# Hybrid decoder layer on 8 cores: two lent weight slots, x rows on ScalarE's queue, mixed rows transposed by DMA

## The chip, the cores and the metric

One Trainium2 chip, all 8 of its cores. The batch of 16 sequences is split, 2 sequences a core; the cores share nothing and run the same program. The metric is the device time in microseconds (us) of the slowest core.

## The reference, cut to what matters

One decoder layer over x of shape (16, 2048, 1024), float32:

```
h = x + W_out( concat[ NSA(8 query heads), Retention(4 heads) ] )    # both read rmsnorm(x) @ W_in
y = h + W_down( relu( rmsnorm(h) @ W_up )^2 )                        # 1024 -> 4096 -> 1024
```

NSA is attention in three branches (compressed blocks, a 256-wide window, the 8 best blocks of 64), each with a sigmoid gate a head; Retention is a chunkwise recurrence with a normalised output and a swish gate. Their outputs stand side by side in 1024 columns, the mixed row. W_out multiplies it, so the mixed rows (tokens on partitions) have to become features (channels on partitions) first: that turn is one of the things the change touches.

## The kernel before, in words

**Chunks and streams.** A core works through 8 chunks (n = 0 to 7) of 512 tokens, 4 row tiles (t) of 128 tokens each. For each chunk there are seven streams of steps: norm of x (x), projections (j), compression (c), values and gates (e), attention (a), retention (r), and the output and feed-forward stream (f). `plan_order` merges the streams of neighbouring chunks into one list of steps. It keeps a model of four engine clocks and of the DMA (`Clocks`), and takes next the open step with the least due time plus a penalty for a modelled stall of TensorE. Each engine then executes its own share of that one list, in order; every engine is in order, and an engine that waits holds back all that stands behind it on its queue. Transfers (`xl`, `wl`, `ws`, `csl`, `out`) are put into the same list when the modelled clock of TensorE has passed their due time.

**Weights.** 26 pieces of weight (1 MB each in bf16, one of 0.56 MB) are read through five slots `WS[0..4]`. Each piece is used once a chunk, 208 uses in all. A use is `wuse`, its end `wfree`; the k-th `wfree` lets load 5 + k begin in the slot that came free. In chunk 0 (for four pieces, B, C, CK and CV, in chunks 0 and 1) a piece comes from the float32 weights, with a cast, by a DMA that POOL issues (line 1757): 30 such loads. Then SP writes it to a bf16 copy in DRAM (`ws`, line 1876), and every later use is loaded from there by SP (line 1839). The first uses come in the order B, C, CK, A, CV, E, R, F of chunk 0, then B and C of chunk 1.

**SP's queue.** SP issues all other transfers, in the order of the list: x rows (`xl`, line 1861), weights from the copy, weights to the copy, cos and sin tables, the outputs. In front of each it waits for the semaphores of that transfer.

**x rows.** Two tiles `xr[0..1]` hold x rows, for the norm of chunk n + 1 (ScalarE line 1232, VectorE line 1447) and again for the residual of W_out (VectorE line 1726). Load u waits until use u - 2 was read. In the list, load 3 (row tile 2's slot) stands behind the norm of row tile 2, and so on.

**Mixed rows to features.** The steps `T m` of the f stream: 8 transposes on TensorE (line 902) into a PSUM bank of ring F, then a copy by ScalarE (line 1247) into one of two tiles `mT`, from which the 16 matmuls of `wout` (line 1165) read. The f stream of chunk n begins with them, behind the last `down` step (line 1198) of chunk n - 1.

**Gates of retention.** `rg` (ScalarE, line 1329) writes exp into one of two tiles `ge`, POOL adds 1 (line 1797), ScalarE takes Ln and Exp (1338, 1340), POOL multiplies with `xw` (1805). `xw` is one tile.

Of the names in the code below: `tok` holds the semaphore and count that a step reached, `ring` takes the next PSUM bank of a ring, `evac` is when a bank is free.

Of the kernel before, what the change touches and what calls it, by code (L numbers as in the profile page):

```python
# [15 lines left out]
CH = 512  # L16
# [109 lines left out]
NSLOT = 5  # L126
RING = {"S": (0, 3), "P": (3, 2), "F": (5, 3)}
# [115 lines left out]
def needs(st):  # L243
# [19 lines left out]
    if kind == "ret":  # L263
        s, p = st[2:]
        if s == 0 and p == 0:
            o += [("rot", n, j) for j in (7, 8, 9, 10)]
        if p == 2:
            o.append(("rv", n, s))
        if p == 6:
            o.append(("rg3", n, s))  # L270
            if n >= 1:
                o.append(("T", n - 1, "m", s))
    if kind == "T" and st[2] == "m":
        o += [("branch", n, 1, 3, "s"), ("ret", n, st[3], 6)]
# [6 lines left out]
    if n >= 1:  # L281
# [8 lines left out]
        if kind == "branch" and st[4] == "s":  # L290
            o.append(("T", n - 1, "m", 3))
# [15 lines left out]
class Clocks:  # L307


    def __init__(self):  # L310
# [3 lines left out]
        self.dma = 6.0  # L314
# [39 lines left out]
    def step(self, st):  # L354
        kind = st[0]
        n = st[1] if len(st) > 1 else None
        if kind == "wuse":
            key, n = st[1]
            proj = key in PROJ_KEYS
            begin = max(self.dma, self.get("free", self.uses - NSLOT))  # L360
            if n <= STORED_AT[key]:
                self.dma = begin + (3.5 if key == "B" else 6.0) + (0.0 if proj and n == 0 else 3.0)
# [5 lines left out]
        elif kind == "wfree":  # L368
            self.put(self.now["pe"] + 0.3, "free", self.frees)
            self.frees += 1  # L370
# [14 lines left out]
        elif kind == "T" and st[2] == "m":  # L385
            b, done = self.dense(0.45, self.get("mix", n), self.get("ret_out", n, st[3]))
            done = self.run("act", 1.05, done)
            self.put(done, *b)
            self.put(done, "feat", *st[1:])
# [184 lines left out]
def plan_order(NT):  # L574
# [32 lines left out]
    due = [(50.0, 0, ("xl", 0)), (50.0, 1, ("xl", 1))]  # L607
    free = ("load", "start", "init", "init2", "cs", "tail", "store", "wfree")
# [10 lines left out]
    def emit(st):  # L619
# [9 lines left out]
        if kind == "rot" and st[2] == 0:  # L629
            transfers(0.0, ("csl", st[1]))  # L630
        if kind == "wout" and st[1]:
# [17 lines left out]
        if kind == "wfree":  # L649
            transfer(max(clocks.now["pe"] + 0.3, stored.get(st[1], 0.0) + 10.0), ("wl", NSLOT + len(freed)))  # L650
            freed.append(st)
# [3 lines left out]
        if kind == "cs":  # L655
            transfer(clocks.get("roped", st[1] - 1, 10), ("csl", st[1]))
        if kind == "store":
# [39 lines left out]
def build(NB=2, NCH=NCH_FULL, consts=None):  # L697
# [20 lines left out]
    with ExitStack() as es:  # L718
        def sb(name, shape, dt=F32):
# [55 lines left out]
        mT = [sb(f"mT{i}", [128, 8, 128], BF16) for i in range(2)]  # L775
# [9 lines left out]
        ge = [sb(f"ge{i}", [128, CH], F32) for i in range(2)]  # L785
# [23 lines left out]
        WS = [sb(f"WS{i}", [128, 4096], BF16) for i in range(5)]  # L809
# [6 lines left out]
                 "lnw_in", "ident_in", "ws_sw0", "ws_sw1", "ws_sw2", "ws_sw3", "ws_sw4",  # L816
                 "ws_in0", "ws_in1", "ws_in2", "ws_in3", "ws_in4",
                 "ws_out0", "ws_out1", "ws_out2", "ws_out3", "ws_out4",
                 "pe_ln", "pe_proj", "pe_rope", "pe_cmp", "pe_score", "pe_pv", "pe_ret", "pe_wout", "pe_up", "pe_down",
                 "act_ln", "act_proj", "act_rope", "act_cmp", "act_exp", "act_mask", "act_ret", "act_mix", "act_up",  # L820
# [36 lines left out]
        slot_of = {i: i for i in range(NSLOT)}  # L857
        prev_of = {}
        next_of = {}
        loaded = NSLOT  # L860
        for st in plan:
            if st[0] == "wuse":
                assert item[st[1]] in slot_of
            if st[0] == "wfree" and loaded < len(keys):
                i = item[st[1]]
                slot_of[loaded] = slot_of[i]
                prev_of[loaded] = i
                next_of[i] = loaded
# [13 lines left out]
        def pe_program():  # L882
            for st in order():
# [6 lines left out]
                elif kind == "T":  # L890
                    _, n, what, t = st
                    b = ring("F")
                    if what == "m":
                        src = mrow[:, t, :]
                        pe.wait_ge(*tok["mix", n])
                        pe.wait_ge(*tok["ret_out", n, t])
                    else:
                        src = rows[rnum[n, what, t] % 2]
# [1049 lines left out]
```

## Time and profile before

| | us |
|---|---|
| median of 3 runs | 2078.39 (2078.31 to 2079.54) |
| the profiled execution, its own time | 2074.83 |
| its span, slowest core (core 3) | 2073.7 |
| spans of the other cores | 2065.3 to 2071.9 |

| engine | busy us | share of the span |
|---|---|---|
| PE (matmuls) | 1842.8 | 89% |
| DVE | 1118.9 | 54% |
| ACT | 1035.2 | 50% |
| POOL | 424.2 | 20% |

The mean granted TensorE clock of the cores is 0.964 to 0.969 of full speed. The two dies agree (medians 2069.9 and 2070.3 us). PE is TensorE's matmul side, DVE VectorE, ACT ScalarE, POOL GpSimd, SP the sync engine, whose queue shows as SPq. Busy shares leave out waiting and the issue of transfers; where an engine's share is high only in a part of the span, the stretches have to be read one by one.

### The profile page before, as it was taken

What the parts mean: (1) busy time and instruction counts of PE and PEld (TensorE: products, weight loads), DVE (VectorE), ACT (ScalarE), POOL (GpSimd) and SP (SyncE); (2) the same over time, 40 slices, a digit from 0 to 9 for tenths busy, and PEclk for the clock granted to TensorE, in tenths of its full rate; (3) what the DMA queues carried; (4) which work ended last, traced back from release to release, by engine and by line L of the source; (5) the groups of instructions that cost most, each with busy time, mean ns of one, the idle gap of its engine ahead of it and who ended that gap; (6) DMA issues with size and microseconds to landing.
All of it is one profiled execution on the core that took longest, in us unless ns stands there. A gap on an engine that the chain in (4) does not pass through costs nothing.

```text
span 2073.7 us, 44994 instructions; the slowest of 8 cores (2065.3 to 2073.7 us)
## 1 busy us (share of the span) xinstructions
PE 1842.8 (89%) x13776; PEld 985.1 (48%) x13776; DVE 1118.9 (54%) x2649; ACT 1035.2 (50%) x2113; POOL 424.2 (20%) x407
## 2 busy tenths in 40 slices
PE   4647877988899999999979998999989998999799
PEld 2234334544554455545545455444555455555344
DVE  5658734675747446473566657474566626342322
ACT  3446434636654557646544356445565465555211
POOL 2200041213012320113112230123112230221122
PEclk9968998999999999999999999999999999999999
DMA  9864586869242454324444353524543235222442
GB/s 200 170 158 103 136 182 173 184 166 258 83 169 82 151 166 156 137 77 146 165 152 144 109 176 129 180 82 164 175 150 126 102 126 181 82 103 103 162 143 101
DMA packets 50914, 298.21 MB, mean 144 GB/s; under 512 B 5952, under 2 KB 6784, under 8 KB 21888
## 3 DMA queue, kind: packets, MB, share of 16 engines
q1 hardware_dynamic: 45216, 263.96, 37.1%
q0 software_dynamic: 5472, 31.37, 9.4%
q8 instruction: 125, 2.05, 0.4%
q14 instruction: 101, 0.83, 0.1%
HBM read 283.11 MB, written 43.57 MB: 158 GB/s over the span
## 4 chain that ended last, share of the span: by engine, by line
PE 68%; DVE 12%; DMA 7%; issue 7%; ACT 4%; POOL 1%; DVEq 1%; SPq 0%; ACTq 0%; POOLq 0%
PE pb L1182 19%; PE pb L1198 19%; PE pb L1046 6%; PE pb L920 5%; PE pb L1165 5%; PE pb L975 4%; PE pb L1086 4%; DMA sb_xr<-x 3%; PE pb L902 1%; DMA sb_WS<-weights 1%; DMA wcache<-sb_WS 1%; ACT sb_PT L1358 1%; DMA sb_xh<-x 1%; DVE sb_rw L1472 1%; PE pb L1054 1%
## 5 line engine op out<-in xcount | busy, mean ns | idle before, releaser
L1358 ACT ACTIVATE sb_PT<-pb 128x512 bf16<-128x512 f32 (+2 forms) x832 | 438.4, 578 | 227.4 <-PE pb L1086 155.6
L1198 PE MATMUL pb<-sb_WS,sb_actT 128*128 128x512 bf16 x2048 | 475.6, 381 | 13.3 <-DVE sb_rw L1472 6.3
L1182 PE MATMUL pb<-sb_T8h,sb_WS 128*128 128x512 bf16 x2048 | 472.5, 382 | 12.6 <-DVE sb_T8h L1458 5.8
L1820 POOL TENSOR_TENSOR sb_actT<-sb_relu_t 128x512 bf16<-128x512 f32 x256 | 275.0, 1077 | 682.3 <-ACT sb_relu_t L1392 681.4
L1739 DVE TENSOR_TENSOR sb_xh<-sb_xh,pb 128x512 f32<-128x512 f32 x256 | 174.8, 685 | 340.1 <-PE pb L1198 339.2
L1182 PEld LDWEIGHTS pb<-sb_T8h,sb_WS 128*128 128x128 bf16 x2048 | 195.2, 98 | 234.1 <-issue 22.2
L1198 PEld LDWEIGHTS pb<-sb_WS,sb_actT 128*128 128x128 bf16 x2048 | 193.5, 98 | 229.3 <-issue 21.2
L1392 ACT ACTIVATE sb_relu_t<-pb 128x512 f32<-128x512 f32 x256 | 152.1, 599 | 285.4 <-PE pb L1182 269.2
L1046 PE MATMUL pb<-sb_QT,sb_ksT 128*128 128x512 bf16 (+3 forms) x640 | 206.7, 355 | 11.5 <-ACT sb_QT L1367 7.5
L920 PE MATMUL pb<-sb_T8x,sb_WS 128*128 128x512 bf16 x704 | 171.8, 388 | 16.0 <-DMA sb_WS<-weights 5.2
L1086 PEld LDWEIGHTS pb<-sb_vs_aug,sb_PT 128*128 128x128 bf16 x2176 | 128.8, 98 | 100.4 <-issue 34.7
L1086 PE MATMUL pb<-sb_vs_aug,sb_PT 128*128 128x65 bf16 x2176 | 160.9, 194 | 16.5 <-ACT sb_PT L1358 14.2
L975 PE MATMUL pb<-sb_WS,sb_T8x 128*128 128x512 bf16 x512 | 124.0, 389 | 8.8 <-DMA sb_WS<-weights 3.0
L1812 POOL CAST sb_state_bf<-sb_state 128x256 bf16<-128x256 f32 x32 | 12.7, 396 | 561.8 <-DVE sb_state L1684 548.9
L1165 PE MATMUL pb<-sb_WS,sb_mT 128*128 128x512 bf16 x512 | 120.2, 389 | 6.9 <-ACT sb_mT L1247 3.2
L902 PE MATMUL pb<-sb_early,sb_rows 128*128 128x128 bf16 x512 | 45.7, 242 | 89.4 <-DVE sb_rows L1447 80.0
L920 PEld LDWEIGHTS pb<-sb_T8x,sb_WS 128*128 128x128 bf16 x704 | 66.8, 99 | 96.7 <-issue 28.4
L1054 PE MATMUL pb<-sb_small,sb_early 128*128 128x128 bf16 x512 | 96.9, 223 | 0.0
L1607 DVE RECIPROCAL sb_rdi<-pb 128x4 f32<-128x4 f32 x128 | 22.6, 177 | 129.6 <-PE pb L1086 128.4
L1472 DVE TENSOR_TENSOR sb_rw<-pb,sb_sin 128x512 f32<-128x512 f32 x88 | 60.2, 684 | 56.2 <-PE pb L949 56.2
L902 PEld LDWEIGHTS pb<-sb_early,sb_rows 128*128 128x128 bf16 x512 | 36.5, 108 | 101.8 <-issue 97.3
L1797 POOL TENSOR_SCALAR sb_ge<-sb_ge 128x512 f32<-128x512 f32 x32 | 62.6, 1956 | 96.2 <-ACT sb_ge L1329 94.7
(162 smaller groups left out, 2504.6 us busy)
## 6 DMA issues: line engine op xcount, KB each, us to landing
sb_WS<-wcache SPq DMA_DIRECT2D x172, 1024.0 KB, 5.6
sb_WS<-weights POOLq DMA_DIRECT2D x28, 1024.0 KB, 15.3
sb_xr<-x SPq DMA_DIRECT2D x56, 512.0 KB, 4.5
wcache<-sb_WS SPq DMA_DIRECT2D x25, 1024.0 KB, 11.1
out<-sb_xh SPq DMA_DIRECT2D x32, 512.0 KB, 4.5
sb_WS<-wcache SPq DMA_DIRECT2D x6, 560.0 KB, 4.6
sb_xh<-x SPq DMA_DIRECT2D x4, 512.0 KB, 10.8
sb_cos<-c_cos SPq DMA_DIRECT2D x8, 256.0 KB, 5.7
```

The costliest lines, as they stand in the source:

```text
L920: mm = pe.matmul(bank[b], w[:, kc, TCOL[name]:TCOL[name] + 128], T8["x"][:, kc, :], start=kc == 0, stop=kc == 7, skip_group_check=True)
L975: mm = pe.matmul(bank[b], T8["x"][:, kc, t * 128:(t + 1) * 128], w[:, kc, :], start=kc == 0, stop=kc == 7, skip_group_check=True)
L1046: mm = pe.matmul(bank[b][:, col:col + hi - lo], kmat[:, g, at_ * 128:(at_ + 1) * 128], q[:, lo:hi], start=i == 0, stop=stage == "c", skip_ ...
L1054: mm = pe.matmul(bank[b][:, c0:c0 + 128], ident, tri[:, 0, :], start=False, stop=True, skip_group_check=True)
L1086: mm = pe.matmul(o3[:, qs, :], pt[:, c0:c0 + 128], v, start=opening, stop=last, skip_group_check=True)
L1165: mm = pe.matmul(bank[b], mT[t % 2][:, kc, :], w[:, kc, :], start=kc == 0, stop=kc == 7, skip_group_check=True)
L1182: mm = pe.matmul(bank[b], w[:, kc, fs * 128:(fs + 1) * 128], T8["h"][:, kc, :], start=kc == 0, stop=kc == 7, skip_group_check=True)
L1198: mm = pe.matmul(bank[b], actT[:, i, t * 128:(t + 1) * 128], w[:, i, :], start=i == 0, stop=i == 7, skip_group_check=True)
L1358: act.activation(PT[slot][:, lo:hi], bank[b][:, lo:hi], AF.Exp, scale=0.125).then_inc(*up("act_exp"))
L1392: act.activation(relu_t[fs % 2], bank[b], AF.Relu).then_inc(*up("act_up"))
L1739: dve.tensor_tensor(dst, dst, bank[b], ALU.add).then_inc(*up("dve_res"))
L1820: pool.tensor_tensor(actT[:, i, :], relu_t[fs % 2], relu_t[fs % 2], ALU.mult).then_inc(*up("pool_up"))
```

## The change

1. **Two lent slots.** `WS` gets two more entries, which are the tiles `actT` (feed-forward activations) and `T8h` (normalised h as features). Loads 5 and 6 go there; both tiles are first written by chunk 0's feed-forward, which now waits for the uses of these two loads. `NFIRST = 7` loads can begin at the start. The lent slots are not filled again, so later loads rotate through five slots as before, but the k-th `wfree` of a slot below 5 now starts load 7 + k.
2. **x rows on ACT's queue.** `xl` moves from SP's program to ScalarE's, with its wait; its first two loads are due at 40 us of the model, not 50.
3. **Mixed rows by DMA.** The steps `T m` go. In their place SP starts a DMA transpose (`mt`) for each row tile, into three tiles `mT`, once the mix and the retention output of the chunk are there and the tile was read. VectorE's later writes to `mrow` wait for the transposes. The planner's model gives it 6.0 us from begin to landing, and takes no engine for it.
4. **Smaller parts.** `ge` is one tile, not two. The constants `tables` are loaded later (due 24 us of the model). The loads that POOL issues are split to at most 4096 bytes of source a piece. Some constants of the planner's DMA model differ, so the merged order differs too.

```
+NMT = 3
+NFIRST = 7
...
 def ffn_steps(n):
-    o = [("T", n, "m", 0), ("T", n, "m", 1), ("wuse", ("O0", n)), ("wuse", ("O1", n)), ("wout", n, 0),
-         ("T", n, "m", 2), ("wout", n, 1), ("ln", n, "h", 0), ("T", n, "m", 3), ("wout", n, 2),
+    o = [("tr", n, 0), ("tr", n, 1), ("tr", n, 2), ("wuse", ("O0", n)), ("wuse", ("O1", n)), ("wout", n, 0),
+         ("tr", n, 3), ("wout", n, 1), ("ln", n, "h", 0), ("wout", n, 2),
...
-        elif kind == "T" and st[2] == "m":
-            b, done = self.dense(0.45, self.get("mix", n), self.get("ret_out", n, st[3]))
-            done = self.run("act", 1.05, done)
+        elif kind == "tr":
+            begin = max(self.get("mix", n), self.get("ret_out", n, st[2]), self.now["pe"] if st[2] >= NMT else 0.0)
+            self.put(begin, "tr", *st[1:])
+            self.put(begin + 6.0, "feat", n, "m", st[2])
...
-    due = [(50.0, 0, ("xl", 0)), (50.0, 1, ("xl", 1))]
-    free = ("load", "start", "init", "init2", "cs", "tail", "store", "wfree")
+    due = [(24.0, 0, ("tables",)), (40.0, 0, ("xl", 0)), (40.0, 1, ("xl", 1))]
+    free = ("load", "start", "init", "init2", "cs", "tail", "store", "wfree", "tr")
...
+        if kind == "tr":
+            transfer(clocks.get(*st), ("mt",) + st[1:])
...
-        mT = [sb(f"mT{i}", [128, 8, 128], BF16) for i in range(2)]
+        mT = [sb(f"mT{i}", [128, 8, 128], BF16) for i in range(NMT)]
-        ge = [sb(f"ge{i}", [128, CH], F32) for i in range(2)]
+        ge = sb("ge", [128, CH], F32)
-        WS = [sb(f"WS{i}", [128, 4096], BF16) for i in range(5)]
+        WS = [sb(f"WS{i}", [128, 4096], BF16) for i in range(NSLOT)]
+        WS += [actT.rearrange("p i n -> p (i n)"), T8["h"].rearrange("p kc n -> p (kc n)")]
...
+                elif kind == "xl":                      # now in act_program, no longer in sp_program
+                        if u >= 2:
+                            act.wait_ge(*tok["xr_read", u - 2])
+                        act.dma_start(xr[u % 2], x_d[n // NCH, r0:r0 + 128, :]).then_inc(*up(f"xr_in{u % 2}", 16))
...
-                elif kind == "T" and st[2] == "m":      # in act_program
-                    act.activation(mT[t % 2], bankh[b].rearrange("p (j q) -> p j q", j=8),
-                                   AF.Copy).then_inc(*up("act_mix"))
...
-                    if ("ge_read", t % 2) in tok:
-                        act.wait_ge(*tok["ge_read", t % 2])
-                    act.activation(ge[t % 2], bank[b], AF.Exp, scale=-1.0).then_inc(*up("act_proj"))
+                    if "ge_read" in tok:
+                        act.wait_ge(*tok["ge_read"])
+                    act.activation(ge, bank[b], AF.Exp, scale=-1.0).then_inc(*up("act_proj"))
...
-                            dve.wait_ge(*tok["T", n - 1, "m", s][1])     # before it writes mrow
+                            dve.wait_ge(*tok["feat", n - 1, "m", s])
...
-                pool.dma_start(slot[:, 0:n], weight_d[cache_row[kind], :, 0:n]).then_inc(*up(name, 16))
+                pool.dma_start(slot[:, 0:n], weight_d[cache_row[kind], :, 0:n], max_dma_last_dim=4096).then_inc(*up(name, 16))
...
+                elif kind == "mt":                      # in sp_program
+                    _, n, t = st
+                    sp.wait_ge(*tok["mix", n])
+                    sp.wait_ge(*tok["ret_out", n, t])
+                    before = (n, t - NMT) if t >= NMT else (n - 1, t + (NMT if t + NMT < 4 else 0))
+                    if before[0] >= 0:
+                        sp.wait_ge(*tok["mT_read", before])
+                    sp.dma_start_transpose(mT[t % NMT], mrow[:, t, :]).then_inc(*up(f"mt_in{t % NMT}", 16))
+                    tok["feat", n, "m", t] = at(f"mt_in{t % NMT}")
```

## Rows read from the trace of the kernel before

**Rows 1.** The page: PE's busy tenths in 40 slices of 51.8 us each.

```profile
PE   4647877988899999999979998999989998999799
```

**Rows 2.** Stretches: bounds; busy us (count) per engine; clock; DMA share; GB/s.

```profile
0.00:95.00 95.00, 55.34 (x398) 27.56 (x399) 58.01 (x96) 37.83 (x81) 21.11 (x26) 0.96 0.92 187
95.00:140.00 45.00, 14.14 (x125) 10.30 (x124) 20.93 (x51) 16.52 (x35) 9.14 (x7) 0.62 0.86 209
275.00:330.00 55.00, 31.35 (x178) 16.13 (x177) 17.12 (x31) 17.07 (x35) 14.49 (x13) 0.76 0.93 218
330.00:500.00 170.00, 160.36 (x1251) 86.99 (x1250) 107.92 (x275) 96.14 (x198) 43.82 (x43) 0.98 0.73 181
500.00:1920.00 1420.00, 1334.64 (x10325) 720.99 (x10323) 780.54 (x1896) 766.83 (x1559) 285.83 (x266) 0.99 0.39 136
```

**Rows 3.** Chain of waits: start us, us, what.

```profile
109.77 19.37 DMA sb_xr<-x
139.89 3.45 PE pb L920 x8
...
303.13 19.61 DMA sb_xr<-x
...
1924.90 0.46 PE pb L902 x8
1925.49 1.03 ACT sb_mT L1247
...
1926.77 3.61 PE pb L1165 x16
```

**Rows 4.** ScalarE in order of time: start us, us, what [idle before].

```profile
107.06 0.63 ACT L1340 ACTIVATE sb_ge<-sb_ge 128x512 f32<-128x512 f32 x1
121.46 1.06 ACT L1232 ACTIVATE sb_rows<-sb_xr 128x1024 bf16<-128x1024 f32 x1 [12.81 <-DMA sb_xr<-x]
129.28 1.06 ACT L1232 ACTIVATE sb_rows<-sb_xr 128x1024 bf16<-128x1024 f32 x1 [5.99 <-DMA sb_xr<-x]
...
291.56 0.63 ACT L1340 ACTIVATE sb_ge<-sb_ge 128x512 f32<-128x512 f32 x1
312.40 1.06 ACT L1232 ACTIVATE sb_rows<-sb_xr 128x1024 bf16<-128x1024 f32 x1 [20.22 <-DMA sb_xr<-x]
322.88 1.06 ACT L1232 ACTIVATE sb_rows<-sb_xr 128x1024 bf16<-128x1024 f32 x1 [8.12 <-DMA sb_xr<-x]
```

**Rows 5.** SP's queue in order of time, around the two stretches and the end.

```profile
99.60 1.10 SPq L1839 DMA_DIRECT2D sb_WS<-wcache  x1
105.61 26.76 SPq L1861 DMA_DIRECT2D sb_xr<-x  x4
...
282.31 0.32 SPq L1876 DMA_DIRECT2D wcache<-sb_WS  x1
301.57 0.32 SPq L1839 DMA_DIRECT2D sb_WS<-wcache  x1
...
1920.66 3.78 SPq L1885 DMA_DIRECT2D out<-sb_xh  x3
```

**Rows 6.** The tile xr: transfers from issue to landing.

```profile
DMA to landing us min/median/max: 3.3/4.5/25.0
```

**Rows 7.** DMA issues: what, count, KB each, median us to landing.

```profile
sb_WS<-wcache SPq DMA_DIRECT2D x172, 1024.0 KB, 5.6
sb_WS<-weights POOLq DMA_DIRECT2D x28, 1024.0 KB, 15.3
```

**Rows 8.** POOL in order of time, at the gates of retention.

```profile
95.76 1.26 POOL L1805 TENSOR_TENSOR sb_rgw<-sb_xw,sb_ge 128x512 bf16<-128x512 f32 x1 [1.45 <-ACT sb_ge L1340]
97.11 2.24 POOL L1797 TENSOR_SCALAR sb_ge<-sb_ge 128x512 f32<-128x512 f32 x1
```

**Rows 9.** Who waited for whom, PE, first 95 us: us in total, times, longest.

```profile
PE pb L920 <- DMA sb_WS<-weights: 5.2, 1, 5.2
PE pb L975 <- DMA sb_WS<-weights: 3.0, 2, 1.7
```

More of the change, by code:

```diff
@@ L271, in needs @@
             if n >= 1:
-                o.append(("T", n - 1, "m", s))
-    if kind == "T" and st[2] == "m":
-        o += [("branch", n, 1, 3, "s"), ("ret", n, st[3], 6)]
+                o.append(("wout", n - 1, s))
+    if kind == "tr":
+        o += [("branch", n, 1, 3, "s"), ("ret", n, st[2], 6)]
     if kind == "proj" and st[2] == 0:
@@ L359, in step @@
             proj = key in PROJ_KEYS
-            begin = max(self.dma, self.get("free", self.uses - NSLOT))
+            begin = max(self.dma, self.get("free", self.uses - NFIRST))
+            self.put(self.uses, "index", st[1])
             if n <= STORED_AT[key]:
-                self.dma = begin + (3.5 if key == "B" else 6.0) + (0.0 if proj and n == 0 else 3.0)
+                self.dma = begin + (3.0 if key == "B" else 5.5) + (0.0 if proj and n == 0 else 3.0)
                 self.put(self.dma + 2.5, "w", st[1])
@@ L368, in step @@
         elif kind == "wfree":
-            self.put(self.now["pe"] + 0.3, "free", self.frees)
-            self.frees += 1
+            if not NSLOT <= self.get("index", st[1]) < NFIRST:
+                self.put(self.now["pe"] + 0.3, "free", self.frees)
+                self.frees += 1
         elif kind == "ln":
@@ L630, in emit @@
             transfers(0.0, ("csl", st[1]))
+        if kind == "init2":
+            transfers(0.0, ("tables",))
+        if kind == "wout":
+            transfers(0.0, ("mt",) + st[1:])
         if kind == "wout" and st[1]:
@@ L649, in emit @@
         if kind == "wfree":
-            transfer(max(clocks.now["pe"] + 0.3, stored.get(st[1], 0.0) + 10.0), ("wl", NSLOT + len(freed)))
-            freed.append(st)
+            if not NSLOT <= clocks.get("index", st[1]) < NFIRST:
+                transfer(max(clocks.now["pe"] + 0.3, stored.get(st[1], 0.0) + 10.0), ("wl", NFIRST + len(freed)))
+                freed.append(st)
         if st in xuses or kind == "lnr" and st[2] == "x" and st[1]:
@@ L856, in build @@
         item = {k: i for i, k in enumerate(keys)}
-        slot_of = {i: i for i in range(NSLOT)}
+        slot_of = {i: i for i in range(NFIRST)}
         prev_of = {}
-        next_of = {}
-        loaded = NSLOT
+        loaded = NFIRST
         for st in plan:
@@ L892, in pe_program @@
                     b = ring("F")
[L893 to L898, printed above, removed]
-                        pe.wait_ge(*tok["rows", n, what, t])
+                    src = rows[rnum[n, what, t] % 2]
+                    pe.wait_ge(*tok["rows", n, what, t])
                     pe.wait_ge(*evac[b])
@@ L1450, in dve_program @@
                         tok["xr_read", xnum[n, "x", t]] = at("dve_ln")
-                elif kind == "T" and st[2] != "m":
+                elif kind == "T":
                     _, n, what, t = st
@@ L1457, in dve_program @@
                         dve.wait_ge(*tok["T8_read", what])
+                    if n == 0 and what == "h" and t == 0:
+                        dve.wait_ge(*tok["wlast", keys[6]])
+                        if STORED_AT[keys[6][0]] == 0:
+                            dve.wait_ge(*tok["cached", 6])
                     dve.tensor_tensor(T8[what][:, :, t * 128:(t + 1) * 128], bankh[b].rearrange("p (j q) -> p j q", j=8),
@@ L1626, in dve_program @@
                             if n >= 1 and g == 0 and r == 0:
-                                dve.wait_ge(*tok["T", n - 1, "m", 3][1])
+                                for t in range(4):
+                                    dve.wait_ge(*tok["feat", n - 1, "m", t])
                             dve.tensor_tensor(mrow[:, :, hq * 64:(hq + 1) * 64], dst, otmp,
@@ L1773, in pool_program @@
                     pool.wait_ge(*tok["x0", 3])
-                    load(2)
-                    load(3)
-                    load(4)
+                    for i in range(2, NFIRST):
+                        load(i)
                 elif kind == "init2":
```

64 lines of the change are left out of this document (27 added, 37 removed).

## The prediction, made before the change was run

> **What bounds the kernel now.** I read the page first, then stretches, then the chain of waits, then the engine that each wait names. The page's slices [rows 1] show PE busy at 9 tenths almost everywhere from 400 us on and gaps before that. The stretches [rows 2] put numbers on it. From 500 to 1920 us PE is busy 1334.6 of 1420 us: it is the bound, and only work taken from it, or from a wait just ahead of it, shortens this part. Two early stretches are different. From 95 to 140 us PE is busy 14.1 of 45 us, from 275 to 330 us 31.4 of 55; 54.5 us of PE's time are idle in these two. The chain of waits [rows 3] has one x-row transfer in each, of 19.37 and 19.61 us. ScalarE in order of time [rows 4] shows who is held: the norms of chunks 1 and 2 wait 12.81, 5.99, 20.22 and 8.12 us for x rows, together 47.1 us, and everything of the next chunk's projections waits for them.
>
> Why so late? An x row tile lands 4.5 us after its issue in the median, 25.0 at worst [rows 6]. SP's queue [rows 5] shows the cause of the second case: a write to the weight copy goes out at 282.31, the next issue is at 301.57, since SP waits for that write before it may refill the slot, and the x row stands behind this wait though the norms that read its tile were over by about 292 [rows 4]. In the first case the issue is prompt (105.61) but the 1 MB transfers of SP's queue issued up to 99.60 are ahead of it in the same ring, and the DMA engines are busy 0.86 of the stretch [rows 2].
>
> At the end, the last `down` is followed at 1924.90 by transposes, ScalarE's copy and, at 1926.77, the first W_out matmul [rows 3]: 1.87 us in which the turn of the mixed rows is open to view.
>
> **x rows on ACT's queue.** They no longer stand behind weights or behind SP's waits. ScalarE is in order too, and load 3 stands behind the norm that consumes load 2, so the two are now strictly one after the other. I work both cases out with that.
>
> Chunk 1: ScalarE is free at 107.06 + 0.63 = 107.7 and issues load 2. Landing: the lower end is 4.5, the upper 15 (an x row behind a full ring). I take 5.5, nearer to the median, as there is no queue ahead of it. So 113.2; the norm's 1.6 us (three small instructions behind the 1.06); load 3 lands at 114.8 + 5.5 = 120.3, against 129.28 now: 9.0 us won.
> Chunk 2: free at 292.2, DMA share 0.93, so I take 7.0: 299.2, 300.8, 307.8 against 322.88: 15.1 us won. With landings of 10 us in both the gains are 0 and 9, with 4.5 us they are 11 and 20.
>
> Behind each stall PE runs at half clock: 8 matmuls take 3.45 us at 139.89, where 16 take 3.61 at 1926 [rows 3], and the granted clock of the two stretches is 0.62 and 0.76 [rows 2]. At least one such group of 8, 1.7 us, repeats at each; I count 2 us for each stretch, 4 in all (0 to 8).
>
> Not all of it stays. From 275 to 330 us the DMA is busy 0.93, from 330 to 500 us 0.73, with PE at 160.4 of 170 [rows 2]: chunk 0's feed-forward reads and copies its weights there, and a PE that is 15 us early meets weights that are not. I give back half of chunk 2's gain, 7.5 us (0 to 15).
>
> What else the moved issue costs: an issue takes about 0.33 us of a queue [rows 5], 56 of them 18 us of ScalarE, against 32 copies of 1.03 us [rows 3] = 33 us that it loses. ScalarE is 54% busy in the long stretch [rows 2], so I count 0. Its waits for the reads ahead of these issues: in the order of the list, 50 of the 54 reads were over when ScalarE got to the place, and the other four cost 8 us of ScalarE in sum. That is 0 on PE, up to 8 us if each became a PE wait.
>
> The Trainium skill (DMA: Bandwidth & Descriptors, "Issuing engines are not separate DMA queues") says that DMAs of all issuers share the same 16 engines and that another issuer only saves its sequencer's time. By that rule alone the x rows would land as late as now; this is my second rival.
>
> **Lent slots, late tables, split loads.** In the first 95 us the DMA is busy 0.92 [rows 2]; loads E and R would be issued at 24 us and not at 48, but into a ring that is full, so they land hardly earlier. PE waited 5.2 + 3.0 us for weights there [rows 9]; these 8.2 us are the upper end of the gain. Against them stands the splitting of the casting loads: its price is not in the trace; by 7 loads and up to 1 us each it is 7 us at most. I take 0 for the sum of both (-7 to +8). The two loads that went out at 109 us go out some 50 us earlier; that clears the ring for x load 2, and is my reason for 5.5 rather than 10.
>
> **Turn of the mixed rows.** Removed: 32 groups of 8 transposes, 0.45 us of PE each (the group at 1924.90 [rows 3]), 14.4 us, of which 28 groups (12.6 us) lie in chunks 0 to 6, where PE is the bound. Added: 32 DMA transposes of 256 KB. What one takes from issue to landing the trace doesn't show. Below: 3.3 us, the fastest x row tile [rows 6]; above: 25.0 us, the slowest; the two nearest by kind are 4.5 (x rows) and 5.6 (1 MB from the copy) [rows 6, 7]. A transpose writes in small pieces, so I take 7.0, a little above the second. The plan leaves 6.0 us and fills them with other streams in chunks 0 to 6; 1.0 us more than planned is a PE wait of 1.0 for the first tile of each chunk (the others are hidden behind 3.45 us of W_out each): 7 us.
>
> In chunk 7 nothing is left to fill in. SP issues outputs until 1924.4 [rows 5], then the transposes: landing at 1931.4, first W_out there and not at 1926.77, so 4.6 us later, less two of the transposes that stood between the W_out steps (0.9): 3.7 us lost.
>
> The Trainium skill (the same page, "Latency and other measured facts") has a measured transpose bandwidth of 261 GB/s; by my estimate from it 256 KB take 1.0 us, and the landing would be like that of a plain small transfer. In rows: with the x row's 4.5 us [rows 6] in place of 7.0 the 7 us of waits vanish and the end loses 1.2 instead of 3.7: the time would be 9.5 us lower. No row of this trace shows a transpose.
>
> **One `ge` tile.** ScalarE's exp for the next gate may not overlap POOL's multiply any more (1.26 us, rg3 at 95.76). POOL's next add starts at 97.11 now; exp could start at 97.0 and end at 97.6, so 0.6 us later [rows 8]. Twice in the opening chain: 1.2 us; later it is hidden by PE's work of other streams.
>
> **Sum.** Won: x rows 9.0 + 15.1, clock 4.0, PE transposes 12.6, together 40.7. Lost: given back 7.5, late transposes 7.0, end 3.7, `ge` 1.2, together 19.4. Net 21.3 us. The profiled execution took 2074.83, the median of the runs is 3.6 higher: 2078.4 - 21.3 = 2057 us.
>
> **The rivals.**
> A. The forecast, 2057; its own range 2043 to 2070.
> B. Larger gain. Nothing is given back (7.5), the transposes land in 4.5 us (9.5 less), and the weights arrive 4 us sooner: 2057 - 21 = 2036. For it: the DMA share falls to 0.39 later [rows 2], so a lag in weights can be made up. Against: it is 0.73 just behind the second stretch.
> C. The 16 engines are the limit, not the queue: x rows land as late as now. The 24.1 + 4.0 - 7.5 = 20.6 us go: 2078. For it: shares 0.86 and 0.93 in the two stretches. Against: 19 us of the second wait are SP standing still, from 282.31 to 301.57.
> D. The other side: the DMA transposes are late. All 8 chunks open with one on PE's path (7 filled for 6.0 us, one bare). Each us above 7.0 costs 8 us; from 21.3 / 8 = 2.7 more, a landing of 9.7 us, the change is a loss. At 12 us: 2057 + 40 = 2097. For it: SP's ring holds 1 MB loads of 5.6 us [rows 7] ahead of them. Against: an x row's median is 4.5 in that same ring.
> E. It doesn't do what it says: ScalarE waits for VectorE's reads and PE for ScalarE, which eats the x rows' gain. 2080.
>
> **How the numbers follow.** Chances: A 0.52, B 0.15, C 0.15, D 0.13, E 0.05. The range of all: from 2035 (B's value) to 2090, where D begins to be dear; A, C, E, most of B and the lower part of D are inside, about 0.8. A measurement of this kernel tells a change from none at about 0.2%, 4.2 us, so "same" is 2074 to 2083. Faster: A, B, and half of C (0.07) = 0.74; same: C 0.06, E 0.03 = 0.09; slower: D 0.13, the rest of C and E 0.04 = 0.17.
>
> **What would show it.** x rows: ScalarE's waits for xr before 330 us fall from 47 to about 24 us, and the stretches 95 to 140 and 275 to 330 show PE busy above 25 and 42 us. Transposes: landing near 7 us, PE's wait ahead of the first W_out of a chunk about 1 us and about 6 us in the last; no L902 on mrow. Given back: more PE waits for WS between 330 and 500 us. I am wrong if the transposes land beyond 10 us, if SP's issue of one holds back weights, or if the new order opens a wait that is not in this list.

## The result and the profile after

The change made the kernel slower. Two of its four runs took 2102.19 and 2104.01 us; the other two, in which one die was slow at a lower clock, stay out of this and of every ratio below. The kernel before took 2078.35 us (median of 4): ratio 1.0119, 95% interval 1.0095 to 1.0143, some 25 us. The forecast was 2057 us with a range from 2035 to 2090: wrong in size and in sign.

The page of the changed kernel, taken on its slowest core, core 6 (the PE line has 40 slices of 52.6 us; the issues as in [rows 7]):

```profile
PE   5647878988898999999979998999989998999799
...
sb_WS<-wcache SPq DMA_DIRECT2D x172, 1024.0 KB, 5.7
sb_xr<-x ACTq DMA_DIRECT2D x56, 512.0 KB, 5.2
sb_WS<-weights POOLq DMA_DIRECT2D x26, 1024.0 KB, 17.5
```

Stretches of the changed kernel, columns as in [rows 2]:

```profile
0.00:95.00 95.00, 49.33 (x346) 24.83 (x346) 47.62 (x77) 32.21 (x71) 19.25 (x23) 0.86 1.02 199
95.00:140.00 45.00, 20.27 (x120) 10.67 (x120) 24.69 (x47) 17.71 (x36) 13.18 (x10) 0.72 0.74 165
275.00:330.00 55.00, 35.99 (x182) 16.42 (x180) 14.98 (x24) 17.30 (x36) 18.18 (x17) 0.84 1.01 207
330.00:500.00 170.00, 158.36 (x1223) 85.45 (x1224) 109.45 (x279) 94.06 (x193) 46.03 (x44) 0.98 0.81 186
```

The two weak stretches gained 6.1 and 4.6 us of PE's busy time against [rows 2]; the first 95 us lost 6.0 and 330 to 500 us lost 2.0. The gaps were not removed. Here is ScalarE in order of time (start us, us, what, [idle before]); its own issues of x rows now stand between the norms:

```profile
118.05 1.06 ACT L1243 ACTIVATE sb_rows<-sb_xr 128x1024 bf16<-128x1024 f32 x1
120.74 0.33 ACTq L1222 DMA_DIRECT2D sb_xr<-x  x1
132.97 1.06 ACT L1243 ACTIVATE sb_rows<-sb_xr 128x1024 bf16<-128x1024 f32 x1 [10.88 <-DMA sb_xr<-x]
134.67 0.33 ACTq L1222 DMA_DIRECT2D sb_xr<-x  x1
138.50 1.06 ACT L1243 ACTIVATE sb_rows<-sb_xr 128x1024 bf16<-128x1024 f32 x1 [3.70 <-DMA sb_xr<-x]
...
301.98 0.33 ACTq L1222 DMA_DIRECT2D sb_xr<-x  x1
315.29 1.06 ACT L1243 ACTIVATE sb_rows<-sb_xr 128x1024 bf16<-128x1024 f32 x1 [12.74 <-DMA sb_xr<-x]
317.13 0.33 ACTq L1222 DMA_DIRECT2D sb_xr<-x  x1
327.24 1.06 ACT L1243 ACTIVATE sb_rows<-sb_xr 128x1024 bf16<-128x1024 f32 x1 [9.59 <-DMA sb_xr<-x]
```

The four waits sum to 36.9 us, where [rows 4] has 47.1 and the forecast had 24. The chain of waits of the changed kernel has the same four transfers (start us, us, what):

```profile
120.74 12.10 DMA sb_xr<-x
134.67 3.69 DMA sb_xr<-x
301.98 13.16 DMA sb_xr<-x
317.13 9.97 DMA sb_xr<-x
```

Landings of 12.1, 3.7, 13.2 and 10.0 us, where I had set 5.5, 5.5, 7.0 and 7.0. Over the whole run the waits of the changed kernel (engine, line, for what: us in total, times, longest) are:

```profile
ACT sb_rows L1243 <- DMA sb_xr<-x: 61.2, 13, 12.7
DVE sb_xh L1733 <- DMA sb_xr<-x: 17.1, 4, 6.4
PE pb L1167 <- DMA sb_mT<-sb_mrow: 11.0, 5, 4.7
...
PE pb L1184 <- DMA sb_WS<-weights: 10.0, 1, 10.0
...
PE pb L922 <- DMA sb_T8h<-weights: 8.2, 1, 8.2
```

Before, ScalarE waited 59.3 us in 8 times (longest 20.2), and VectorE 1.7 us for x rows. So the row transfers of the rest of the run became later, not earlier: behind the two stretches ScalarE's waits for x rows rise from 12.2 to 24.3 us, and VectorE's, at the residual sum, from 1.7 to 17.1 (slowest cores; in the mean of all eight from 11.6 to 18.9 and from 1.9 to 17.2).

The last two lines show a third change. In the first 510 us PE waits 29.5 us for weights in the changed kernel and 7.1 us in the kernel before (mean of the eight cores; [rows 9] has 5.2 + 3.0 on core 3).

By stage, the median over the eight cores, from the trace's starts of the first W_out matmul and of the last `down` of each chunk. Chunk 0 runs here from its first W_out to its last `down`, each later chunk from last `down` to last `down`; the last columns are of chunk 7:

| us | start to first W_out | chunk 0 | 1 | 2 | 3 | 4 | 5 | 6 | last `down` to W_out | W_out to first `up` | span |
|---|---|---|---|---|---|---|---|---|---|---|---|
| before | 212.8 | 289.6 | 262.1 | 250.6 | 229.4 | 239.7 | 237.7 | 197.4 | 2.3 | 27.5 | 2070.3 |
| after | 227.7 | 283.8 | 260.2 | 255.5 | 235.6 | 238.4 | 239.1 | 196.4 | 4.9 | 30.4 | 2094.4 |

The opening loses 14.9 us, of which chunk 0 gives 5.8 back; chunks 2 and 3 lose 11.1; the end loses 5.5.

The end of the changed kernel (PE, SP's queue, VectorE; start us, us, what, [idle before]):

```profile
1948.86 13.34 PE L1167 MATMUL pb<-sb_WS,sb_mT 128*128 128x512 bf16 x48 [4.68 <-DMA sb_mT<-sb_mrow]
1966.30 1.01 PE L905 MATMUL pb<-sb_early,sb_rows 128*128 128x128 bf16 x8 [4.10 <-DVE sb_rows L1449]
...
1943.92 5.29 SPq L1889 DMA_TRANSPOSE sb_mT<-sb_mrow  x3
...
1964.10 1.28 DVE L1733 TENSOR_TENSOR sb_xh<-sb_xr,pb 128x512 f32<-128x512 f32 x2 [4.56 <-DMA sb_xr<-x]
```

PE waits 4.68 us for the first transpose. A second wait of 4.10 us follows, and the last line says why: VectorE waits 4.56 us for a residual row.

### The profile page after: what moved, and what is told of

It is laid out like the page before. It is cut to its first block, busy times and chain, and to the rows that moved or that the text cites. A ratio compares the mean times of both kernels' runs of the same rounds, so it can differ in the third digit from the quotient of the medians.

```text
span 2103.0 us, 44439 instructions; the slowest of 8 cores (2085.2 to 2103.0 us)
## 1 busy us (share of the span) xinstructions
PE 1847.8 (88%) x13520; PEld 973.4 (46%) x13520; DVE 1128.9 (54%) x2649; ACT 1008.3 (48%) x2081; POOL 429.3 (20%) x407
## 3 DMA queue, kind: packets, MB, share of 16 engines
q0 software_dynamic: 16992, 31.37, 10.3%
## 4 chain that ended last, share of the span: by engine, by line
PE 63%; DVE 13%; DMA 10%; issue 7%; ACT 5%; POOL 1%; DVEq 1%; ACTq 0%; SPq 0%; POOLq 0%
PE pb L1184 18%; PE pb L1200 17%; PE pb L1048 6%; DMA sb_xr<-x 5%; PE pb L922 5%; PE pb L1167 4%; PE pb L977 4%; PE pb L1088 3%; DMA sb_WS<-weights 3%; ACT sb_rows L1243 2%; ACT sb_PT L1360 1%; DVE sb_rw L1478 1%; DVE sb_rw L1486 1%; DVE sb_ysb L1709 1%; DMA sb_mT<-sb_mrow 1%
## 5 line engine op out<-in xcount | busy, mean ns | idle before, releaser
L1184 PE MATMUL pb<-sb_T8h,sb_WS 128*128 128x512 bf16 x2048 | 484.7, 388 | 30.9 <-ACT sb_relu_t L1394 10.7
L1048 PE MATMUL pb<-sb_QT,sb_ksT 128*128 128x512 bf16 (+3 forms) x640 | 205.3, 353 | 10.3 <-ACT sb_QT L1369 8.0
L922 PE MATMUL pb<-sb_T8x,sb_WS 128*128 128x512 bf16 x672 | 165.3, 391 | 11.8 <-DVE sb_T8x L1464 4.6
L977 PE MATMUL pb<-sb_WS,sb_T8x 128*128 128x512 bf16 x480 | 116.7, 390 | 12.5 <-DMA sb_WS<-weights 8.4
L922 PEld LDWEIGHTS pb<-sb_T8x,sb_WS 128*128 128x128 bf16 x672 | 63.5, 100 | 87.6 <-issue 25.9
L1167 PEld LDWEIGHTS pb<-sb_WS,sb_mT 128*128 128x128 bf16 x512 | 49.6, 100 | 75.4 <-issue 24.1
## 6 DMA issues: line engine op xcount, KB each, us to landing
sb_WS<-weights POOLq DMA_DIRECT2D x26, 1024.0 KB, 17.5
```

The lines of the kernel that those rows point to most:

```text
L922: mm = pe.matmul(bank[b], w[:, kc, TCOL[name]:TCOL[name] + 128], T8["x"][:, kc, :], start=kc == 0, stop=kc == 7, skip_group_check=True)
L977: mm = pe.matmul(bank[b], T8["x"][:, kc, t * 128:(t + 1) * 128], w[:, kc, :], start=kc == 0, stop=kc == 7, skip_group_check=True)
L1048: mm = pe.matmul(bank[b][:, col:col + hi - lo], kmat[:, g, at_ * 128:(at_ + 1) * 128], q[:, lo:hi], start=i == 0, stop=stage == "c", skip_ ...
L1167: mm = pe.matmul(bank[b], mT[t % NMT][:, kc, :], w[:, kc, :], start=kc == 0, stop=kc == 7, skip_group_check=True)
L1184: mm = pe.matmul(bank[b], w[:, kc, fs * 128:(fs + 1) * 128], T8["h"][:, kc, :], start=kc == 0, stop=kc == 7, skip_group_check=True)
```

## The experiments

My theory after the result: ScalarE's order makes the x rows late. Its rivals were the transposes in SP's queue, the split loads, and the lent slots. I first did one part at a time on the kernel before.

**Split loads alone.**

```
-                pool.dma_start(slot[:, 0:n], weight_d[...]).then_inc(...)
+                pool.dma_start(slot[:, 0:n], weight_d[...], max_dma_last_dim=4096).then_inc(...)
```

> The kernel before with one edit: POOL's casting weight loads are split to at most 4096 bytes of source a piece; the order of every engine is unchanged. Theory 1 (the opening is late because the casting loads are slower and yield to the other queues when split): the early stretch ends later, loads F of chunk 0 lands some 7 us later than 78.6, whole time +5 to +12 us. Rival (the split is free and the lateness of the opening comes from lent slots and their order): within 2 us of before.

Measured: 0.9997 (0.9954 to 1.004). No loss is seen, though the interval is wide and reaches 8 us. Inside the run two things move against each other. A casting load lands in 19.2 us in place of 14.7 (mean over the cores of their medians), and PE's waits for weights before 510 us rise from 7.1 to 20.2 us. ScalarE's waits for x rows before 335 us fall from 45.6 to 31.9 us. So the split trades late weights for earlier x rows.

**x rows on ScalarE's queue alone.** `xl` goes from `sp_program` to `act_program` with its wait, and nothing else.

> The kernel before with one edit: the x-row transfers are issued by ScalarE and not by SP, at the same places of the list. My prediction's step says 24 us less waiting for x rows and 15 to 25 us less in all. Rival (the 16 engines are full in those stretches, so the rows land as late; in the middle of the run ScalarE gets to each issue later than SP did, by 2 us in the mean): 0 to +8 us, with ScalarE's waits for x rows spread over all chunks.

Measured: 2091.5 us, 1.0054 (1.0036 to 1.0072): this part alone makes the kernel slower. Its chain of waits around the two stretches (start us, us, what):

```profile
106.81 15.55 DMA sb_xr<-x
124.20 10.32 DMA sb_xr<-x
295.86 15.73 DMA sb_xr<-x
313.58 12.78 DMA sb_xr<-x
```

The issues are as early as forecast (106.81 against my 107.7), but the landings are 10 to 16 us from ScalarE's queue, too. In the kernel before, SP issued the same row at 105.61 [rows 5] and its norm began at 121.46 [rows 4], 15.9 us later: from a queue of its own the row took as long. The chain has one transfer per stretch before [rows 3] and two in series here: the second is issued only when the norm of the first is through. The sum in the first stretch is 15.55 + 10.32 = 25.9 us. The norm of row tile 3 begins at 134.66 and 326.50 us, where the forecast had the row landed at 120.3 and 307.8 and the kernel before begins it at 129.28 and 322.88. This settles the opening's gain: there is none. ScalarE's waits for x rows before 335 us rise from 45.6 to 52.2 us (mean of the eight cores), and by stage the first W_out begins at 218.1 us and not at 212.8. My expectation of 15 to 25 us less missed, and so did its rival, which stopped at +8: it is +11.

A second loss shows in the middle of the run. First the kernel before, chunk 3's norms, VectorE's read of row tile 0 and SP's issue, then the same of this kernel:

```profile
726.89 0.75 DVE L1447 TENSOR_SCALAR sb_rows<-sb_xr,sb_rstd 128x1024 bf16<-128x1024 f32 x1 [3.54 <-ACT sb_rstd L1238]
...
726.72 1.06 ACT L1232 ACTIVATE sb_rows<-sb_xr 128x1024 bf16<-128x1024 f32 x1
733.61 1.08 ACT L1232 ACTIVATE sb_rows<-sb_xr 128x1024 bf16<-128x1024 f32 x1
...
727.72 0.33 SPq L1861 DMA_DIRECT2D sb_xr<-x  x1
```

```profile
727.01 0.75 DVE L1458 TENSOR_SCALAR sb_rows<-sb_xr,sb_rstd 128x1024 bf16<-128x1024 f32 x1 [3.55 <-ACT sb_rstd L1249]
...
726.84 1.06 ACT L1243 ACTIVATE sb_rows<-sb_xr 128x1024 bf16<-128x1024 f32 x1
732.09 0.33 ACTq L1222 DMA_DIRECT2D sb_xr<-x  x1
738.07 1.06 ACT L1243 ACTIVATE sb_rows<-sb_xr 128x1024 bf16<-128x1024 f32 x1 [4.12 <-DMA sb_xr<-x]
```

What frees a tile is VectorE's read behind the norm (lines 1447 and 1458). It ends at 727.64 and 727.76. SP issues at 727.72, 0.1 us after it, and ScalarE at 732.09, 4.3 us after it, behind other work of its own list. The norm of row tile 2 then comes 4.5 us later, at 738.07, with a wait of 4.12 us where there was none. Over all 54 such issues of core 3 the median delay behind the read that frees the tile is 0.07 us with SP and 1.8 us with ScalarE.

**Transposes alone** (with three `mT` tiles and one `ge` tile).

```
+                    sp.dma_start_transpose(mT[t % NMT], mrow[:, t, :]).then_inc(*up(f"mt_in{t % NMT}", 16))
```

> The kernel before with the mixed rows turned by DMA transposes into three tiles (and one ge tile, which makes room for the third); loads, x rows and planner's DMA constants as before. The prediction's step: -12.6 for PE, +3.7 at the end, and, with the landing of 3.8 us that the changed kernel showed, no wait in the chunks between: -6 to -9 us. Rival (transposes hold SP's queue for 1.4 us each and their stream order opens other waits in chunks 2 to 4): +5 to +15 us.

Measured: 1.0005 (0.9991 to 1.0018): nothing; neither -6 to -9 us nor the rival's +5 to +15. The waits, the tile `mT` and its issues in this kernel (durations ns min/median/max):

```profile
PE pb L1164 <- DMA sb_mT<-sb_mrow: 12.0, 6, 5.0
...
L1879 SPq DMA_TRANSPOSE sb_mT<-sb_mrow x32: 1216/1450/3567, 213.5 to 1937.8; - x32
...
DMA to landing us min/median/max: 3.0/3.9/8.0
```

PE is busy 1831.6 us, before 1842.8, so 11.2 us of work are gone. 12.0 us come back as waits for `mT`: 2.6 us in chunk 0, 5.0 in the last, and four of 0.3 to 1.9 us between. Chunk 0 is bare as well: on this core the first transpose is issued at 213.5 us and the first W_out begins at 220.1, so this one took over 6 us. From 510 to 1900 us PE's waits (mean of cores 1 to 5) rise from 81.3 to 89.0 us; those for VectorE's residual sum `xh` go from 2.5 to 12.8, and for its `rw` from 8.7 to 14.4. A reading of it, which no run tests: with its transposes gone PE is at VectorE's results sooner.

**Lent slots alone**, then **the changed kernel with its x rows given back to SP**, **the changed kernel with its turns on PE**, and **without the split**.

> The kernel before with the two lent slots alone: seven loads may begin at the start; no split, tables at the old place, x rows by SP. Theory 1: 0 to -10 us, as the pieces come no later than before and two loads leave the stretch of chunk 1's norm. Rival (more loads in flight make the urgent one, F of chunk 0, later): +5 to +12 us, PE waiting for weights at 60 to 90 us by 8 us and more.

> The changed kernel with the x-row transfers given back to SP, at the same places of the list. Theory 2 (x rows on ScalarE's queue cost by the later issue in every norm from chunk 4 on, and in the last chunk by a residual row that lands late): 15 to 25 us below the changed kernel, so within 5 us of the kernel before. Rival (the other parts carry what x rows alone did not, 1.2% less 0.5%): only 8 to 11 us below it.

> The changed kernel with the mixed rows transposed on TensorE and copied by ScalarE as before; lent slots, split loads, x rows on ScalarE's queue, one ge tile stay. Theory 2: the end of the run is shorter by 5 to 7 us (no wait for the DMA transposes, no 4 us wait for the residual row), the middle within 5 us: 5 to 12 us below the changed kernel. Rival (transposes were neutral alone, so they are neutral here): within 3 us of it.

> The changed kernel without the split of the casting loads. If the split makes the weights of the opening late (8.4 and 8.2 us PE waits near 66 to 86 us), they come up to 7 us earlier: 5 to 8 us below the changed kernel. Rival (alone it was no cost): within 3 us of it.

Measured: lent slots 0.9998 (0.9987 to 1.0009), neutral. x rows by SP 0.999 (0.9969 to 1.0011): one part given back takes the whole loss away, 27 us. Turns on PE 1.0067 (1.0049 to 1.0085), some 11 us below the changed kernel, as expected. Without the split 1.017 (1.0141 to 1.0199): 5 to 8 us less was expected, or within 3 us, and it is some 10 us more. That is the time of the slowest core; the median of the cores in the profiled runs is 2094.5 us against 2094.4, so on most cores the split is worth nothing here either. The trade is the one of the split alone: without it PE's waits for weights before 510 us fall from 29.5 to 15.4 us, and its waits for the normalised rows `rows` rise from 36.1 to 63.1. Why the slowest core gains from the split isn't shown.

**Transposes and x rows together on the kernel before.**

> The kernel before with the DMA transposes and the x rows on ScalarE's queue, nothing else. Sum of the two alone: +0.05% and +0.54%, that is +12 us. Theory 2 (they meet in the last chunk, where three transposes hold SP for 5.3 us and the late residual row holds VectorE): +18 to +25 us, nearly all of the changed kernel's loss. Rival (slots, split and planner constants carry the other half): +10 to +14 us.

Measured: 1.016 (1.0131 to 1.0188). Alone they cost 0.05% and 0.54%, together 1.6%, more than either expectation: two parts work against each other. The place that I expected, the last chunk, is not it: last `down` to first `up` of chunk 7 takes 34.3 us with both and 34.4 with transposes alone. VectorE's waits for residual rows are 3.2 us with transposes alone (mean of the eight cores, 0.7 to 4.8) and 17.9 with both (11.3 to 25.3).

**Residual rows by SP, norm rows by ScalarE, with the transposes**, to test this.

```
-                    if u < len(xuse):
+                    if u < len(xuse) and xuse[u][1] == "x":          # in act_program; the others in sp_program
```

> Transposes and x rows as in the run with both, but the x rows of the residual go out by SP again, those of the norm stay on ScalarE's queue. Theory 4 (with DMA transposes the W_out steps stand closer, and the residual rows that ScalarE issues late hold VectorE by 15 us, PE by the rest; that is the part beyond the sum of the two): it falls from 1.016 to 1.006 or less. Rival (it is in the norms too): it stays above 1.010.

Measured: 1.0114 (1.0088 to 1.0141), VectorE's wait for residual rows 2.8 us (mean of the eight cores). I had named 1.006 or less as the mark of my theory and above 1.010 as that of the rival, so the theory as stated missed: late residual rows are a part, by the medians about half (0.46) of the 1.0 point by which the two together exceed their sum, and the two intervals touch. The opening is little of it: the first W_out comes 3.8 us later with transposes alone, 5.3 with x rows alone and 10.3 with both. By stage the largest excess is 3.7 us in chunk 3. Of the excess of some 21 us, the median core of the profiled runs shows 9.8 (26.2 against 2.7 + 13.7); the rest is the slowest core falling further behind the others (10.1 us behind the median with both, 3.4 before). The other half isn't explained.

**SP's queue, but as late as ScalarE.** The x rows stay in SP's queue; SP waits until ScalarE has done all that stands ahead in the list.

```
+                        if u >= 2:
+                            for name in ("act_ln", "act_proj", ..., "act_up"):
+                                if count[name]:
+                                    sp.wait_ge(*at(name))
```

> The kernel before, x rows still issued by SP, but SP first waits until ScalarE has finished all that stands ahead of that place in the list: the time of issue of ScalarE's queue without its issue cost, its blocking and its own ring. Theory 3 (what x rows on ScalarE cost is the late issue: the norm of row tile 2 begins 4 us later from chunk 4 on, 11 against 7 us behind that of tile 1): +8 to +13 us, as x rows alone. Rival (the cost is ScalarE's own time, or the separate ring): within 3 us of before.

Measured: 2096.4 us, 1.0072 (1.0048 to 1.0096). No instruction was added to ScalarE, the ring is SP's, and the loss is there. ScalarE in the middle of the run:

```profile
733.33 1.06 ACT L1232 ACTIVATE sb_rows<-sb_xr 128x1024 bf16<-128x1024 f32 x1
742.89 1.06 ACT L1232 ACTIVATE sb_rows<-sb_xr 128x1024 bf16<-128x1024 f32 x1 [2.55 <-DMA sb_xr<-x]
749.60 1.06 ACT L1232 ACTIVATE sb_rows<-sb_xr 128x1024 bf16<-128x1024 f32 x1 [2.39 <-DMA sb_xr<-x]
```

The same pattern as with ScalarE's queue: SP's issues go out 3.1 us (median) behind the read that frees the tile, and ScalarE's waits for x rows behind 335 us are 25.1 us, where x rows alone on ScalarE's queue have 17.5 and the kernel before 11.6 (mean of the eight cores). A reservation: SP's other transfers stand behind these waits as well. Of these the weights are not the cause, as PE waits 7.4 us for them in the whole run against 7.3 before. The later issue is longer than ScalarE's, and so is the loss, 15 us, where 8 to 13 was expected.

**One `ge` tile alone**, and **the turn on PE for the last chunk only** (x rows by SP, transposes for chunks 0 to 6).

> The kernel before with one ge tile and nothing else. The prediction's term: +1.2 us. Rival (the 5 us that W_out of chunk 0 began later with transposes alone come from here): +4 to +6 us.

> The changed kernel with x rows by SP, and with the last chunk's mixed rows turned on TensorE. Against x rows by SP alone (0.999 of before): the end has 5.0 us between the last down and W_out where before has 2.3, and 29.0 against 27.5 us from there to the first up: 4 us less, 0.997 of before. Rival (the end is bound by the residual rows): within 1 us of x rows by SP.

Measured: 0.9986 (0.997 to 1.0003) and 0.9985 (0.9959 to 1.0012). So one `ge` tile costs nothing and does not explain the late opening of the transposes alone. With the last turn on PE the end is 4.1 us shorter by its stages (2.3 + 27.6 against 4.9 + 29.1 us), but the two whole times, 0.999 and 0.9985, can't be told apart.

**A third x tile.** If lateness after the read is the cause, the cure is a tile that is free already. One `ge` tile and a smaller scratch (3584 for 4096) make room on the kernel before; SP issues as before. The smaller scratch was not run by itself.

```
-        xr = [sb(f"xr{i}", [128, D], F32) for i in range(2)]
+        xr = [sb(f"xr{i}", [128, D], F32) for i in range(3)]
...
-                        if u >= 2:
-                            sp.wait_ge(*tok["xr_read", u - 2])
+                        if u >= 3:
+                            sp.wait_ge(*tok["xr_read", u - 3])
```

> The kernel before with a third x-row tile (room from one ge tile and a smaller descriptor buffer), x rows by SP: load u waits for the read of load u - 3, so row tile 2 of a norm is there before the norm begins. If x rows are what opens the early stalls: waits for xr before 330 us fall by the 12.8 and 20.2 us of row tile 2 in part, and the run is 5 to 15 us shorter. Rival (the DMA engines are full there and row tile 3 takes the wait over): within 4 us of before.

Measured: 2048.29 us (2045.7 to 2049.19), 0.983 (0.9797 to 0.9863): faster than both kernels, by 35 us where 5 to 15 was expected. Stretches, ScalarE in order of time, and its wait in this kernel:

```profile
95.00:140.00 45.00, 22.14 (x162) 14.04 (x161) 26.64 (x72) 20.29 (x45) 9.56 (x9) 0.70 0.89 214
275.00:330.00 55.00, 39.05 (x253) 20.39 (x252) 23.50 (x61) 21.71 (x45) 14.17 (x14) 0.84 0.98 232
...
110.49 1.06 ACT L1234 ACTIVATE sb_rows<-sb_xr 128x1024 bf16<-128x1024 f32 x1
122.62 1.06 ACT L1234 ACTIVATE sb_rows<-sb_xr 128x1024 bf16<-128x1024 f32 x1 [10.30 <-DMA sb_xr<-x]
...
306.92 1.06 ACT L1234 ACTIVATE sb_rows<-sb_xr 128x1024 bf16<-128x1024 f32 x1 [17.85 <-DMA sb_xr<-x]
...
ACT sb_rows L1234 <- DMA sb_xr<-x: 28.2, 2, 17.9
```

The landing didn't become shorter (4.8 us in the median, 31.8 at worst). Row tile 2 of each chunk is there when its norm comes (110.49, no wait), only row tile 3 waits, and only in chunks 1 and 2: 28.2 us in 2 waits for 59.3 in 8. PE is 22.1 and 39.1 us busy in the two stretches, 8.0 and 7.7 more than before.

**Three tiles with ScalarE's queue**, and **three tiles with lent slots and split loads.**

> Three x-row tiles, x rows issued by ScalarE. Theory 3 (ScalarE's queue costs by late issue only, and a third tile gives the slack that hides it): within 4 us of three tiles by SP, 0.983. Rival (the issue from ScalarE has a cost of its own, 11 us as with two tiles): 0.988 to 0.990.

> Three x-row tiles by SP, with the lent slots and the split casting loads of the change, nothing else of it. Either part was neutral alone. If weights are the next bound of the opening once x rows are there early: 2 to 8 us below three tiles alone, 0.979 to 0.982. Rival (neutral again): 0.983.

Measured: 0.9841 (0.9823 to 0.9858) and 0.9894 (0.9873 to 0.9915). With a spare tile the queue makes no difference. ScalarE in the middle of the run with ScalarE's queue:

```profile
709.25 0.33 ACTq L1222 DMA_DIRECT2D sb_xr<-x  x1
710.98 1.07 ACT L1243 ACTIVATE sb_rows<-sb_xr 128x1024 bf16<-128x1024 f32 x1
```

The issue is late, 4.3 us behind the read before it, which ends at 704.92, and the norm just behind the issue has its row already; it is a later row that is issued. So the 56 issues themselves cost nothing that can be measured. Lent slots and split loads were expected to gain or to be neutral, and cost 0.6 points here: the first W_out begins at 216.7 us, with three tiles alone at 206.7. The traces name the wait. ScalarE waits still less for x rows (14.2 against 24.5 us before 335 us), but PE waits 31.6 us for weights before 510 us, with three tiles alone 7.8. On the kernel before it was 20.2 with the split, 11.9 with the lent slots and 7.1 with neither. So both parts add to it, the split more; one at a time with three tiles wasn't run.

## Why the prediction was wrong

**The step that failed: x rows on ACT's queue** (24.1 + 4.0 - 7.5 us won, ScalarE's moved issue at 0). Alone it was +11 us (1.0054). Two of its terms were wrong.

1. *Landing.* I took 5.5 and 7.0 us, as the row "has no queue ahead of it". Measured from ScalarE's own queue: 15.6, 10.3, 15.7 and 12.8 us with this part alone, 12.1, 3.7, 13.2 and 10.0 in the changed kernel. In the first stretch 19.37 us [rows 3] became two in series, as I had said, but each of 10 us and more, so the norm of row tile 3 came 5.4 us later and not 9.0 earlier. This is what rival C said, that the 16 engines are the limit at shares of 0.86 and 0.93, and the Trainium skill's rule (DMA: Bandwidth & Descriptors, "Issuing engines are not separate DMA queues") agrees with these rows: another issuer saved the issue's wait, not the transfer's. I had quoted both and gave C 0.15. With 10 us as the landing, a bound that I had worked out, the gain was 0 and 9; the rows took longer even than that. The 4.0 us for the clock did not come either: with this part alone the granted clock of the two stretches is 0.57 and 0.81, where [rows 2] has 0.62 and 0.76.

2. *The issue's place in ScalarE's list.* I asked whether ScalarE would have to wait for the reads ahead of its issues (50 of 54 were over) and put 0. The question to ask was how late the issue goes out. SP mostly stands idle at its wait and issues 0.07 us (median) after VectorE's read has freed the tile; ScalarE comes by 1.8 us after it in the median and 4.3 us in the case shown, since it has other work in between. With two tiles that delays the norm after the next: 4.12 us of wait at 738.07 where there was none. No rival had this as a loss; E had it as eating the gain and stopping at 2080. SP's queue with ScalarE's lateness (1.0072) and ScalarE's queue with a spare tile (0.9841) part the lateness from the queue and from the issue's own time: in the middle of the run it is the lateness.

ScalarE's waits before 335 us did fall in the changed kernel, from 45.6 to 34.9 us (mean of the eight cores). The queue did not do it, as it raised them alone (52.2); the split alone lowered them to 31.9 and the lent slots alone to 39.6. With the x rows given back to SP they are 27.8.

**Turn of the mixed rows: held in its sum, in part by luck.** 14.4 us of PE's work over the whole run, 12.6 of them in chunks 0 to 6: 11.2 measured over the whole run. Late transposes 7.0: 12.0 less the 5.0 of the end, 7.0. End 3.7: 2.9 + 1.7 us by the stages of the transposes alone. With `ge` the sum was -0.7 us; 1.0005 is +1. But the median landing was 3.8 to 3.9 us, not 7.0, and the waits have another make-up, so their size of 7.0 was luck: 2.6 us in chunk 0, which I had counted as filled, and four of 0.3 to 1.9 us. SP also needs 5.29 us to issue three of them (at 1943.92). And something works against the gain that I had not named: from 510 to 1900 us PE waits 10.3 us more for VectorE's `xh` and 5.7 more for its `rw`; as other waits shrink, its waits in all rise by 7.7 us. Rival D, late transposes, was wrong.

**The parts together.** I had added the parts up. Transposes and x rows are not additive: +0.05% and +0.54% became +1.6%. PE runs three W_out steps without a turn between them (48 matmuls in 13.34 us), so the residual rows are needed sooner, just when ScalarE issues them later; VectorE waits 17.1 us. By the medians that is about half of the excess.

**Lent slots, tables, split: 0 in the whole time of each alone** (0.9998, 0.9997; the late tables were not run alone), but not inside the run. I had the 8.2 us of PE's waits for weights as what could be gained. They grew to 29.5 us in the changed kernel, 20.9 of them before 95 us and 8.4 at 230 to 330 us, and the earlier x rows did not make up for them in the opening. My reason for the short landing, a ring cleared by the two earlier loads, did not show: the DMA share from 95 to 140 us fell from 0.86 to 0.74 and the row still took 12.1 us.

**`ge`:** 1.2 us of loss forecast; 0.9986 (0.997 to 1.0003), no loss.

Of the signs that I named, ScalarE's early waits fell to 36.9, not 24 us; PE's busy time rose to 20.3 and 36.0, not past 25 and 42. More waits for weights between 330 and 500 us, the sign of the 7.5 us given back, did not show (0.1 us); they came earlier.

What stays open: the other half of the excess of transposes with x rows; why the slowest core gains from the split; why the first W_out comes 3.8 us later with the transposes alone; and 7 us of the changed kernel's opening, which is 14.9 us late where the parts alone give 3.8 + 5.3 us, 0.3 for the lent slots and -1.5 for the split, 7.9 in sum. Lent slots and split together made the opening 10.0 us later with three tiles, so these two do not add up either.

## What to carry to other kernels

When a transfer is moved to the queue of an engine that computes, ask how long after the buffer is free that engine comes by, not only whether it must wait there; an engine that idles at its wait issues at once. Where a load is issued by the reader's release of a buffer, try a third buffer before another queue: here it took ScalarE's waits for x rows from 59.3 to 28.2 us and was worth 1.7% (2048.3 us), while ScalarE's queue with two buffers cost 0.5%. Before a landing from an empty ring is taken as short, read the share of all DMA engines in that stretch, and when two parts both lean on one transfer, or load the same DMA engines, do not add their results.

## What the runs showed of the hardware

- A DMA transpose of 128 x 1024 bf16 from SBUF to SBUF lands in 3.8 us in the median of the changed kernel (3.0 to 12.8), but holds SP's queue for 1.4 us (1.2 to 5.9), where a plain issue takes 0.33 us. The bandwidth of the Trainium skill (DMA: Bandwidth & Descriptors, "Latency and other measured facts") gives an estimated 1.0 us for its bytes; by that estimate most of the 3.8 us is something else, and no run shows what.
- 512 KB of x rows land in 3.3 us at best. With a DMA share of 0.83 and 0.97 (x rows alone on ScalarE's queue, 95 to 140 and 275 to 330 us) they took 10.3 to 15.7 us, though nothing stood ahead of them in their own queue.
- Casting loads in smaller pieces: the queue of POOL has 16992 packets in place of 5472 for the same 31.37 MB, and takes 9.9% of the DMA time with the split alone and 10.3% in the changed kernel, in place of 9.4%. A casting load of 1 MB lands in 19.2 us in place of 14.7, and the x rows near it wait less (31.9 us in place of 45.6).
